# Streams that transpose and split their own input, norms by tiles in one block, and expert loads issued in the route

### What does this kernel compute?

```python
# first block, layers i = 0, 1
y = swa_sink_gqa(h, ...)            # layer 0; mla(h, ...) in layer 1; both end in o @ w_o
h = layer_norm(alpha * h + y, ln_g[i, 0], ln_b[i, 0])
y = hier_moe(h, ...)                # router, 32 experts of 1024x512, top 2, weighted sum
h = layer_norm(alpha * h + y, ln_g[i, 1], ln_b[i, 1])
...
# second block, each layer
u = modulate(rmsnorm(x, norm_mix_g[layer]), sh1, sc1) @ w_in[layer]
mixed = concat(gla_mixer(u), short_conv(u), neighbourhood_attention(u))
x = x + g1 * (mixed @ w_out[layer])
x = x + g2 * conv_ffn(modulate(rmsnorm(x, norm_ffn_g[layer]), sh2, sc2), ...)
```

### What does the change do?

`fused_stream` takes the place of eight calls of `stream` (the two projections of the latent layer's middle become one call). It transposes its input's rows on TensorE, and splits each piece straight from PSUM, at the unit of the first column block that needs it; the split input stays in SBUF for the later blocks. It has four buffers for split weights instead of two, and the last four units are multiplied job by job. `norm_turn` does statistics, normalising, transposes and, where wanted, the expert combine and the split tile by tile in one block; gain and bias go into the eviction of the transposes. The route issues the experts' first six loads, splits two of them, and gathers the first tokens.

```diff
+    def fused_stream(self, name, sources, ntok, blocks, loads=()):
...
+        nc, sem = self.nc, self.Sems(self, name)
+        R, S = 4, 4
+        raw_in = [sem(f"raw_in{r}") for r in range(R)]
...
+        def new_pieces(u):
+            c, i, k = units[u]
+            if given or c:
+                return []
+            late = split_order[i + 1:] if u == begin[1] - 1 else []
+            return [p for p in range(len(pieces)) if pieces[p][0] == k or pieces[p][0] in late]
...
+                for u, (c, i, k) in enumerate(units):
+                    w = blocks[c][1]
+                    act.wait_ge(raw_in[u % R], 16 * (u // R + 1))
+                    if u >= S:
+                        act.wait_ge(used, u - S + 1)
+                    act.copy(WS[0][:, u % S, 0:w], W[:, u % R, 0:w]).then_inc(w_high, 1)
+                    for p in new_pieces(u):
+                        kk, a, b, t = pieces[p]
+                        if t is not None:
+                            act.wait_ge(turned, t + 1)
+                        act.copy(XS[0][:, kk, a:b], source_of(p)).then_inc(x_high, 1)
+                    for g in leaves_after(u):
+                        leave(g)
+                for g in range(first_job[C - 1], first_job[C]):
+                    leave(g)
...
+                for u, (c, i, k) in enumerate(units):
+                    w = blocks[c][1]
+                    dve.wait_ge(w_high, u + 1)
+                    dve.tensor_tensor(WS[1][:, u % S, 0:w], W[:, u % R, 0:w],
+                                      WS[0][:, u % S, 0:w].bitcast(F32), ALU.subtract).then_inc(w_low, 1)
+                    for p in new_pieces(u):
+                        kk, a, b, t = pieces[p]
+                        dve.wait_ge(x_high, p + 1)
+                        dve.tensor_tensor(XS[1][:, kk, a:b], source_of(p), XS[0][:, kk, a:b].bitcast(F32),
+                                          ALU.subtract).then_inc(x_low, 1)
+                    for g in leaves_after(u):
+                        leave(g)
+                for g in range(first_job[C - 1], first_job[C]):
+                    leave(g)
...
+                def turn_piece(p):
+                    k, a, b, t = pieces[p]
+                    if t >= 2:
+                        pe.wait_ge(x_low, turned_pieces[t - 2] + 1)
+                    for j in range(a // P, b // P):
+                        ins_ = pe.transpose(self.ps[:, turn_banks[t % 2], j * P - a:(j + 1) * P - a],
+                                            sources[k][1][j], ident)
+                    ins_.then_inc(turned, 1)
+                def products(u, g):
+                    c, i, k = units[u]
+                    _, t, out, _ = jobs[g]
+                    w = blocks[c][1]
+                    for first, second in ((0, 0), (0, 1), (1, 0)):
+                        ins_ = pe.matmul(psum_of(g), XS[first][:, k, t * P:(t + 1) * P], WS[second][:, u % S, 0:w],
+                                         start=(i == 0 and first + second == 0),
+                                         stop=(i == len(blocks[c][2]) - 1 and first == 1))
+                    return ins_
...
+                ahead = [p for p in turned_pieces]
+                for p in ahead[0:2]:
+                    turn_piece(p)
+                nxt = 2
+                for u, (c, i, k) in enumerate(units):
+                    if u >= U - AT_END:
+                        continue
+                    ready(u)
+                    if not given and u == begin[1]:
+                        pe.wait_ge(x_low, len(pieces))
+                    for g in range(first_job[c], first_job[c + 1]):
+                        if i == 0 and g >= 8:
+                            pe.wait_ge(out_a if by_act[g - 8] else out_v, turn[g - 8] + 1)
+                        ins_ = products(u, g)
+                    ins_.then_inc(used, 1)
+                    count = sum(1 for p in turned_pieces if pieces[p][0] == k)
+                    for p in ahead[nxt:nxt + max(count, 1)]:
+                        turn_piece(p)
+                    nxt += max(count, 1)
+                for g in range(first_job[C - 1], first_job[C]):
+                    for u in range(U - AT_END, U):
+                        if g == first_job[C - 1]:
+                            ready(u)
+                        if units[u][1] == 0 and g >= 8:
+                            pe.wait_ge(out_a if by_act[g - 8] else out_v, turn[g - 8] + 1)
+                        ins_ = products(u, g)
+                    ins_.then_inc(last_done, 1)
+        ctx.close()
+        self.end(sem)
...
+    def norm_turn(self, name, tiles, kind, eps, loads=(), combine=None, finish=None, turn=None, beside=None):
...
+        def evac(eng, i):
+            k, part = items[i]
+            a, b, scale, bias = turn["parts"][part]
+            eng.wait_ge(turned, b)
+            dst, src = turn["XT"][:, k, a * P:b * P], self.ps[:, k, 0:(b - a) * P]
+            if by_dve[i]:
+                eng.tensor_scalar(dst, src, scale[:, k:k + 1], bias[:, k:k + 1], ALU.mult, ALU.add).then_inc(out_v, 1)
+            else:
+                eng.activation(dst, src, ACT.Identity, bias=bias[:, k:k + 1], scale=scale[:, k:k + 1]).then_inc(out_a, 1)
...
+                def statistics(t):
+                    src = tiles[t][0]
+                    if combine:
+                        dve.wait_ge(weighted, t + 1)
+                        order.done(dve.scalar_tensor_tensor(out=src, in0=src, scalar=ALPHA, in1=YT[:, t, 0, :],
+                                                            op0=ALU.mult, op1=ALU.add))
+                        order.done(dve.scalar_tensor_tensor(out=src, in0=YT[:, t, 1, :], scalar=weight[:, t, 1:2],
+                                                            in1=src, op0=ALU.mult, op1=ALU.add))
+                    for c in range(2):
...
+                for t in range(n):
+                    statistics(t)
+                    if t >= 1:
+                        scale(t - 1)
+                    if t == 1 and turn and "prepare" in turn:
+                        dve.wait_ge(loaded, 16 * len(loads))
+                        turn["prepare"](dve, order)
+                        dve.sem_inc(prepared, 1)
+                scale(n - 1)
+                for i in range(len(items)):
+                    if by_dve[i]:
+                        evac(dve, i)
+                    if i >= 2 and "XS" in turn:
+                        lower(i - 2)
+                if turn and "XS" in turn:
+                    lower(len(items) - 2)
+                    lower(len(items) - 1)
+                if finish:
+                    dve.wait_ge(loaded, 16 * len(loads))
+                    for t in range(n):
+                        dve.wait_ge(turned if turn else normed, t + 1)
+                        order.done(dve.tensor_tensor(tiles[t][1], tiles[t][1], finish[0], ALU.mult))
+                        order.done(dve.tensor_tensor(tiles[t][1], tiles[t][1], finish[1], ALU.add))
...
+            if turn:
+                @block.tensor
+                def _(pe):
+                    for t in range(n):
+                        part = [i for i, (a, b, _, _) in enumerate(turn["parts"]) if a <= t < b][0]
+                        first = turn["parts"][part][0]
+                        pe.wait_ge(normed, t + 1)
+                        for k in range(KD):
+                            if part and t == first:
+                                i = items.index((k, part - 1))
+                                pe.wait_ge(out_v if by_dve[i] else out_a, count[i])
+                            ins_ = pe.transpose(self.ps[:, k, (t - first) * P:(t - first + 1) * P],
+                                                tiles[t][1][:, k * P:(k + 1) * P], self.const("ident"))
+                        ins_.then_inc(turned, 1)
...
     def out_projection(self, name, O, w_dram):
 
-        with ExitStack() as ctx:
-            OT = self.sbuf(ctx, "oT", [P, KD, T])
-            self.transpose_rows(name + "_T", O, NT, OT)
-            self.stream(name, OT[:, :, :], KD, [
-                self.rows_block(w_dram[c], BANK, NT, lambda t, c=c: self.H[:, t, c * BANK:(c + 1) * BANK],
-                                lambda t: ("residual", ALPHA)) for c in range(2)])
-    def route(self, layer, cm):
+        self.fused_stream(name, self.turned_rows(O, NT), T, [
+            self.token_block(w_dram[c], BANK, NT, range(KD), lambda t, c=c: self.H[:, t, c * BANK:(c + 1) * BANK],
+                             lambda t: ("residual", ALPHA)) for c in range(2)])
+    def turned_rows(self, X, tiles):
+        return [("turn", [X[:, t, k * P:(k + 1) * P] for t in range(tiles)]) for k in range(KD)]
...
+    def route(self, layer, cm, LG, ex):
...
                     sp.dma_start(self.rows.rearrange("(t p) d -> p t d", p=P), H[:, :, :]).then_inc(rows_out, 16)
                     sp.wait_ge(filled, 1)
                     sp.dma_start(table.rearrange("(p n) o -> p (n o)", p=P), sentinel[:, :]).then_inc(table_filled, 16)
```

(120 more changed lines are left out.)

420 lines of the change are left out of this document (281 added, 139 removed).

### Where does the old version spend its time?

The page is one execution under the profiler, slowest core; times in us unless marked ns, Lnnn a source line. Parts: engine busy times, 40 slices in busy tenths (PEclk is TensorE's granted clock), DMA queues, the critical chain, the costliest instruction groups (busy, mean ns, idle before and its releaser), DMA issues. The chain is left out here.

```text
span 4514.7 us, 52057 instructions
## 1 busy us (share of the span) xinstructions
PE 3520.9 (78%) x17658; PEld 2873.8 (64%) x17658; DVE 2716.2 (60%) x3483; ACT 2124.2 (47%) x2675; POOL 692.6 (15%) x308
## 2 busy tenths in 40 slices
PE   6767999836957999756987676699896887567987
PEld 5755776635746777534877455588775786356865
DVE  4657999755548999785455534444344564544545
ACT  3527999723427999664344102333233543024433
POOL 0015343400014344300001220000000010400000
PEclk9878999968978999878999778899998998788998
DMA  2018999821019999874110001111121210012222
GB/s 95 15 53 338 419 417 411 330 74 40 18 51 376 418 416 415 325 303 179 58 59 5 1 1 47 56 57 65 56 61 42 63 57 1 1 43 76 102 79 79
DMA packets 138621, 643.54 MB, mean 143 GB/s; under 512 B 22002, under 2 KB 34132, under 8 KB 74836
## 3 DMA queue, kind: packets, MB, share of 16 engines
q1 hardware_dynamic: 126340, 620.51, 35.8%
q0 software_dynamic: 10592, 16.81, 1.0%
q10 hardware_dynamic: 1536, 4.26, 0.2%
HBM read 636.87 MB, written 24.55 MB: 147 GB/s over the span
## 5 line engine op out<-in xcount | busy, mean ns | idle before, releaser
L1484 DVE TENSOR_TENSOR w_low<-w_raw,w_high 128x2048 fp32r<-128x2048 f32 x392 | 881.7, 2284 | 62.2 <-ACT w_high L1548 60.1
L1548 ACT CAST w_high<-w_raw 128x2048 fp32r<-128x2048 f32 x392 | 746.0, 1910 | 79.2 <-DMA w_raw<-in_moe_down_dram 40.6
L531 PE MATMUL banks<-w_high,x_high 128*128 128x512 f32 (+3 forms) x1324 | 522.0, 394 | 147.4 <-DVE w_low L452 118.8
L419 ACT CAST w_high<-w_raw 128x512 fp32r<-128x512 f32 (+3 forms) x321 | 190.5, 593 | 695.6 <-PE banks L531 623.1
L531 PE MATMUL banks<-w_low,x_high 128*128 128x512 f32 (+3 forms) x1324 | 505.8, 382 | 0.0
L531 PE MATMUL banks<-w_high,x_low 128*128 128x512 f32 (+3 forms) x1324 | 504.8, 381 | 0.0
L1388 PE MATMUL banks<-w_high,x_split 128*128 128x512 f32 x1024 | 418.1, 408 | 60.6 <-DVE w_low L1484 55.1
L1388 PE MATMUL banks<-w_low,x_split 128*128 128x512 f32 x1024 | 403.2, 394 | 0.0
L531 PEld LDWEIGHTS banks<-w_high,x_high 128*128 128x128 f32 x1324 | 256.8, 194 | 229.2 <-DVE w_low L452 152.9
L2472 PE MATMUL banks<-x_high,w_high 128*128 128x512 f32 (+1 forms) x1056 | 318.8, 356 | 37.8 <-DVE w_low L2512 37.8
L2472 PE MATMUL banks<-x_low,w_high 128*128 128x512 f32 (+1 forms) x1056 | 317.9, 355 | 0.0
(11 more groups left out here) (376 smaller groups left out, 6823.4 us busy)
## 6 DMA issues: line engine op xcount, KB each, us to landing
w_raw<-in_moe_gate_dram SPq DMA_DIRECT2D x132, 1024.0 KB, 10.6
w_raw<-in_moe_up_dram SPq DMA_DIRECT2D x132, 1024.0 KB, 10.2
w_raw<-in_moe_down_dram SPq DMA_DIRECT2D x132, 1024.0 KB, 10.9
w_raw<-in_w_ada_dram SPq DMA_DIRECT2D x48, 1024.0 KB, 10.6
w_raw<-in_ffn_w_up_dram SPq DMA_DIRECT2D x44, 1024.0 KB
w_raw<-in_ffn_w_down_dram SPq DMA_DIRECT2D x88, 256.0 KB, 2.7
w_raw<-in_w_cols_dram SPq DMA_DIRECT2D x48, 256.0 KB, 2.7
y<-expert_rows SPq DMA_DIRECT2D x8, 1024.0 KB, 8.9
```

What stands on the lines that cost most here:

```text
L419: act.copy(WS[0][:, rest % S, 0:w], W[:, rest, 0:w])
L531: ins_ = pe.matmul(psum_of(g), st[:, rest % S, a:b], mv[:, rest % S, x:y], start=start and first + second == 0, stop=stop and first == 1)
L1484: dve.tensor_tensor(WS[1][:, v % LOW, :], WR[:, v % RAW, :], WS[0][:, v % HIGH, :].bitcast(F32), ALU.subtract).then_inc(low, 1)
L1548: act.copy(WS[0][:, v % HIGH, :], WR[:, v % RAW, :]).then_inc(high, 1)
```

### How long did it take before?

| | us |
|---|---|
| median of three runs | 4522.56 |
| the profiled execution's own time | 4516.56 |
| its span | 4514.7 |
| TensorE busy (matmuls) | 3520.9 (78%) |
| VectorE busy | 2716.2 (60%) |
| ScalarE busy | 2124.2 (47%) |
| GpSimd busy | 692.6 (15%) |
| data moved | 643.54 MB, mean 143 GB/s |

### What did the forecast say?

Nothing bounds the whole kernel; the gain comes only from seams, short phases between barriers. Terms of 40, 25, 30, about 50 less 10, and 25 sum to 160 us, less 20 for moved waits: 4382 us, range 4340 to 4440.

### What happened to the run time?

Change in run time: -3.3%.

The changed kernel took 4370.1 us (median of 4 runs, 4367.38 to 4375.52) where the kernel before, run beside it, took 4521.2 us (4 runs, 4516.4 to 4523.04): a ratio of 0.9669, 95% interval 0.9652 to 0.9686, or 151.1 us less. The profiled executions differ by 148.6 us (spans 4514.7 and 4366.1), with a mean granted clock of 0.887 before and 0.896 after; TensorE is busy for 3520.9 us before and 3521.6 after, so the gain is time in which it stood idle, not faster products.

What follows compares the result with a forecast made beforehand.

Steps and rivals of the forecast that it cites:

- Phases between barriers bound the kernel where the change acts: Short phases between barriers, where engines wait for each other: the whole gain comes from these; long loops keep their code.
- Streams and the mixers' output: Eight of twelve streams: about 50 us less 10 from weight low-part waits; separate transposes and loads of gates: 25 us.
- The pieces inside the first column block cost 10 us: Streams: transposes now standing inside the first column block take 10 us off the about 50 gained.
- the strongest way to the other side: Seven remaining streams: pieces' transposes and splits delay the first column block some 15 us each, about 4560 us; slower 0.03.
- One call instead of two, four buffers: Streams: two become one, and four buffers close the gaps, within the about 50 us less 10.
- Four modulated norms: Norm, scale and transposes: overlap by tiles cuts 25.3 us to 17; two also lose a split phase; about 40 us.
- Four layer norms: Layer norms with transposes: 27.4 us to about 20 by folding gain into eviction; two take in the combine; 25 us.
- Experts' early start: Both expert layers: loading and splitting weights and gathering tokens in the route takes most of VectorE's 16.03 us idle; 30 us.
- 20 us off for waits that only move: Whole sum: 20 us deducted for waits that only move, such as ScalarE evicting all pieces of a norm alone.

### Why was the prediction right in its sum, and where its terms were off?

The prediction was 4382 us, range 4340 to 4440; the kernel took 4370.1 instead of 4521.2. The main cause of the 151.1 us is the new stream, which makes its own input: the stages with streams and with the mixers' output are 88.4 us shorter in the trace, out of 148.6. With four of the streams' calls (first projection, two output projections, up-projection) put back to a transpose phase and the old stream, the kernel took 4417.06 us, 47.0 longer. That the total came out so near is partly luck, as misses in opposite directions cancelled; of the terms only that of the layer norms came out at its size.

- *Phases between barriers bound the kernel where the change acts, and the gain comes from them alone.* Right. The GLA, whose code is the same, even lost 6.3 us, at a granted clock of 0.75 and 0.73 where it had 0.77 and 0.76. Why stays open: with GpSimd's clears moved to another place in the routes its two stages took 242.1 and 207.7 us, as in the kernel before (242.0 and 207.4).
- *Streams and the mixers' output: 40 for the streams, 25 for separate transposes and gates.* Under-sized, 88.4 us for 65. The step that failed is the one that took the gain to be the waits for a weight's low half. These fell from 118.8 to 71.1 us, and a new wait of 20.3 for the first pieces stands beside them. More of the gain lay in phases that vanish: in the first output projection, the first product began 12.55 us after the first transpose, now 4.8, and its tail, from the last product to the next phase, went from 3.3 to 1.5 us. The GLA output stage with its transposes and gates alone fell from 26.0 to 14.8 and from 20.0 to 11.0. Of the 28.4 us in which TensorE stood idle ahead of these transposes, from which the prediction drew part of its 25, nothing went: 27.9 us (15.83 and 12.10) still stand ahead of the stream's first transposes, under the GLA norm.
- *The pieces inside the first column block cost 10 us.* Under-sized. With all pieces made before the first product, the products behind were 24.3 us faster in the six calls read, though they began 51.7 later. So the pieces cost some 24, of which about 12 are the transposes' own time and none is waiting for a piece, and their early start brings 52; net, that kernel took 4398.85, 28.8 us longer. This is also why the strongest way to the other side (pieces that hold up the first block by some 15 us in each of seven calls) did not come: the price is about 4 us a call. By the prediction's own terms (105 us lost, 95 returned by norms and experts, 20 taken off) that way would have given some 4553 us, not 4560.
- *One call instead of two, four buffers.* Right in kind. The up-projection as one call has products for 48.2 us where two calls of the old stream have 62.2 (both without pieces beside products), with 7.55 us of idle time at the second call's start. With two buffers for split weights instead of four, and only the last unit multiplied job by job, the kernel took 4401.49 us: the second mixer's output projection 75.9 instead of 55.5, the first's 5.1 more, mostly tail, the other streams within 2.
- *Four modulated norms from 25.3 to 17, with a split phase saved in two: 40 us.* Over-sized: 20.8 us. The step that failed is that statistics, normalising and transposes would overlap over the whole phase. The norm takes 20.3 us: VectorE does statistics for 11.6 us before it evicts anything, then evicts 4.9 us and waits 3.3 for the last two tiles' transposes, which in turn wait until the first four tiles' evictions free their banks. So statistics, evictions of four tiles and those of two stand one behind the other.
- *Four layer norms: 25 us.* Right in sum, 24.3 us, not in its parts. The two before the routers gave 10.0 and 9.9; the two with the combine taken in gave -1.2 and 5.5, as in the first of these the rows' gain and bias come only after the split (VectorE, 903.0 to 913.0 us, a tail of 10).
- *Experts' early start: 30 us.* The mechanism fits the trace and 29.5 us came in the experts, where the first token split no longer waits 16.03 us but 2.66. But the route, which the prediction took to be free, grew by 12.3 us in two layers; the term is 17.2 net. Most of it is shown, in two stretches that follow one another. From the router's load to the first scatter into the slot table the two layers took 35.3 and 34.3 us, now 38.1 and 38.3; with GpSimd's clears moved behind its scatters 35.7 and 35.6. From there to the read of the table they took 11.3 and 11.1, now 14.0 and 14.1; with VectorE's subtractions of the weights moved out 11.3 and 11.1. So 1.6 us of the 12.3 stay open, if both hold together, which no run tried. No run put the loads and the gather back behind the route, so the 29.5 us are read from the two traces.
- *20 us off for waits that only move.* Losses of about this size came, but as longer instructions in the routes (12.3 us) and transposes among the products, less as waits that moved.

What the 88.4 us are made of is only partly shown. Of the 43.4 us that the stages of the four calls lost when they were put back, 14.4 hang on pieces beside the products, 8.0 on weights asked for early, 14.0 on the up-projections' products as one call of the new stream, 3.6 on tails; 3.4 are open. In the mixers' stages, with 31.4 us, 13.5 hang on pieces beside the products and 3.4 on weights asked for early; the old stream was not put back there. The gains of the norms are read from the two traces alone.

### What carries over to other kernels?

Where a phase is a transpose, a split and a barrier in front of a stream, fold it into the stream and price it as the whole time from the first transpose to the first product, not as the waits in the stream; half of an earlier start may be paid back in the first block. The overlap inside the norm was bounded by the engine that stands at both of its ends, so add up such an engine's instructions first. Work that is put into an idle stretch of one engine can hold up another: look at the short instructions beside it, since one of 0.18 us turned into 2.9 here. And before an idle time is counted as a gain, look at what fills it on the other engines: of 28.4 us under the GLA norm 27.9 stayed.

### What did the runs show of the hardware?

Two engines held each other up. VectorE's 128x16 TENSOR_SCALAR took 2.50 and 2.87 us while GpSimd cleared 128x1024 buffers, and 0.18 us when it did not; it ended only after three clears in a row (291.03 + 2.50 = 293.53, the third clear ends at 293.50). GpSimd's indirect scatters took 2.78 and 1.89 us beside VectorE's subtractions of two 128x2048 halves, and 0.97 without. The Trainium skill, "SBUF — State Buffer", section "Who interferes with whom", states that VectorE and GpSimd contend for one shared port pair, an exclusive lock; that tensor_scalar can enter a mode that takes the pair; and that a VectorE instruction with two SBUF inputs contends with a GpSimd instruction that reads SBUF. By both pairs of numbers (2.50 against 0.18 us, 2.78 against 0.97), this case's traces agree that the two engines hold each other up; which ports were taken they do not show.

TensorE's clock was lower beside most of a row of short hand-overs. With two buffers for split weights, TensorE stood idle for 2.1 us before four units of products in the second mixer's output projection; over the first two of them the mean granted clock was 0.76, most products started 0.42 us apart, about twice the 0.22 of the unit's last ones, as at the lower of the clock's two levels (1.2 and 2.4 GHz), and some 13 us later, without idle time, the clock was 1.00. Not each such idle time went with a lower clock: after the fourth, 2.09 us long, the granted clock was 1.00 and the products started 0.23 us apart from the second on. A unit took 7.09 us where it takes 3.20 with four buffers; in the stage 10.8 us of idle time and a tail longer by 2.2 went with 20.4 us.

Code and data being the same, the first layer's convolved FFN took 387 us in three profiles and 393 to 394 in five, at the same granted clock of 0.98 in the two that follow (columns: stretch; its length; then busy us and instructions of TensorE's matmuls, its weight loads, VectorE, ScalarE and GpSimd; granted clock; DMA share; GB/s):

```profile
2856.00:3243.00 387.00, 368.63 (x2112) 322.17 (x2112) 169.94 (x221) 126.32 (x108) 0.00 (x0) 0.98 0.17 60
```

for the kernel before and, in the kernel with two buffers,

```profile
2743.00:3137.00 394.00, 375.57 (x2112) 325.53 (x2112) 169.80 (x220) 126.27 (x108) 0.00 (x0) 0.98 0.17 59
```

TensorE is busy for 368.63 and 375.57 us with the same 2112 products. What sets it is open; 6.8 us is more than some of the effects measured here, so single profiles were compared stage by stage.
